# Next head's scores and maximum behind the first values tile in a sparse attention

### What is the reference?

```python
s_s = jnp.einsum('bqghd,bgqkd->bghqk', qblk, kg) * scale      # selected keys
p_s = masked_softmax(s_s, smask)
o_s = jnp.einsum('bghqk,bgqkd->bqghd', p_s, vg)
...
s_w = jnp.einsum('bqghd,bkgd->bghqk', qblk, kwin) * scale     # window of 512 keys
p_w = masked_softmax(s_w, wmask)
o_w = jnp.einsum('bghqk,bkgd->bqghd', p_w, vwin)
...
o = gates[..., 0:1] * o_cmp + gates[..., 1:2] * o_slc + gates[..., 2:3] * o_win
```

### What was edited?

In a step that has tiles beside it, and whose own scores are made, the head's exponential (on VectorE: its inverse) and the first tile now come ahead of the later head's scores (on VectorE: its maximum); the other tiles follow as before. Steps without tiles (head 0 of each job) are as before. ScalarE's own order is the same in both, since it has no part in `score`.

```diff
         for m in range(HEAD_JOBS):
             J, h = divmod(m, HPG)
+            softened, tiles_here = False, beside(J, h)
+            if made > m and tiles_here:
+                soften(J, h)
+                tile(J - 1, *tiles_here.pop(0))
+                softened = True
             while made < HEAD_JOBS and users[made] < m:
                 score(*divmod(made, HPG))
                 made += 1
-            soften(J, h)
-            for n, key in beside(J, h):
+            if not softened:
+                soften(J, h)
+            for n, key in tiles_here:
                 tile(J - 1, n, key)
```

### What did one profiled run look like?

The page is one execution under the profiler, slowest core; times in us unless marked ns, Lnnn a source line. Parts: engine busy times, 40 slices in busy tenths (PEclk is TensorE's granted clock), DMA queues, the critical chain, the costliest instruction groups (busy, mean ns, idle before and its releaser), DMA issues. The chain is left out here.

```text
span 2988.9 us, 36004 instructions
## 1 busy us (share of the span) xinstructions
PE 2803.1 (94%) x13398; PEld 2275.6 (76%) x13398; DVE 1518.2 (51%) x1877; ACT 1372.9 (46%) x2131; POOL 1279.4 (43%) x780
## 2 busy tenths in 40 slices
PE   6999698989899799999999799999998999999998
PEld 5898476767667688888788687788777788887877
DVE  2005687878876554454655311222566455545544
ACT  3233678777865544444443323211354444444332
POOL 1303544443534566665434222111433766664433
PEclk8999799989999999999999899999999999999999
DMA  3102100000005222222545212433644222223553
GB/s 144 43 24 48 30 8 10 6 10 8 24 25 174 78 91 78 82 85 92 196 148 184 99 56 70 156 124 111 223 157 132 78 85 81 82 80 125 191 178 125
DMA packets 122954, 279.39 MB, mean 93 GB/s; under 512 B 41954, under 2 KB 58658, under 8 KB 115746
## 3 DMA queue, kind: packets, MB, share of 16 engines
q1 hardware_dynamic: 122788, 277.18, 27.6%
HBM read 216.39 MB, written 60.75 MB: 93 GB/s over the span
## 5 line engine op out<-in xcount | busy, mean ns | idle before, releaser
L1196 PE MATMUL banks<-seven,up_z_hi 128*128 128x512 f32 x1056 | 327.0, 391 | 9.3 <-ACT up_h_v L1004 8.4
L670 POOL TENSOR_TENSOR ffn_down_w_lo<-ffn_down_raw_w,ffn_down_w_hi 128x1024 fp32r<-128x1024 f32 x88 | 213.5, 2429 | 283.3 <-ACT ffn_down_w_hi L537 283.3
L709 DVE TENSOR_TENSOR ffn_down_p_lo<-ffn_down_raw_p,ffn_down_p_hi 128x512 fp32r<-128x512 f32 x88 | 207.4, 2363 | 184.7 <-ACT ffn_down_p_hi L542 184.6
L2460 DVE TENSOR_TENSOR att_pT_lo<-banks,att_pT_hi 128x512 fp32r<-128x512 f32 (+1 forms) x296 | 201.0, 688 | 78.6 <-ACT att_pT_hi L2349 52.7
L1196 PEld LDWEIGHTS banks<-seven,up_z_hi 128*128 128x128 f32 x1056 | 197.5, 188 | 54.9 <-ACT up_h_v L1004 12.6
L1196 PE MATMUL banks<-seven,up_x_hi 128*128 128x512 f32 x704 | 221.8, 397 | 14.4 <-DVE seven L744 10.6
L836 PE MATMUL banks<-ffn_down_w_hi,ffn_down_p_hi 128*128 128x512 f32 x704 | 217.8, 391 | 6.6 <-DVE up_cg L1159 3.5
L1196 PE MATMUL banks<-seven,up_y_hi 128*128 128x512 f32 x704 | 217.7, 391 | 3.8 <-DVE seven L765 3.8
L2349 ACT ACTIVATE att_pT_hi<-banks 128x512 fp32r<-128x512 f32 (+1 forms) x296 | 174.8, 595 | 96.9 <-PE banks L2543 94.6
L836 PE MATMUL banks<-ffn_down_w_lo,ffn_down_p_hi 128*128 128x512 f32 x704 | 216.8, 389 | 0.0
L836 PE MATMUL banks<-ffn_down_w_hi,ffn_down_p_lo 128*128 128x512 f32 x704 | 216.8, 389 | 0.0
(11 more groups left out here) (336 smaller groups left out, 6923.2 us busy)
## 6 DMA issues: line engine op xcount, KB each, us to landing
up_raw<-in_ffn_w_up SPq DMA_DIRECT2D x44, 1024.0 KB, 4.9
ffn_down_raw_w<-in_ffn_w_down SPq DMA_DIRECT2D x88, 512.0 KB, 3.7
gated<-up_cg SPq DMA_DIRECT2D x44, 512.0 KB, 2.6
ffn_down_raw_p<-gated SPq DMA_DIRECT2D x88, 256.0 KB, 3.8
sg_down_raw_w<-in_sg_w_out SPq DMA_DIRECT2D x32, 512.0 KB, 3.7
out_raw_w<-in_nsa_w_out SPq DMA_DIRECT2D x16, 512.0 KB, 4.4
ffn_down_x<-x_mid SPq DMA_DIRECT2D x16, 512.0 KB, 4.4
v_raw<-in_sg_w_v SPq DMA_DIRECT2D x16, 512.0 KB, 3.7
```

The costliest lines, as they stand in the source:

```text
L670: self.nc.gpsimd.tensor_tensor(self.w_lo[s][:], self.raw_w[j % 2][:], self.w_hi[s][:].bitcast(F32), ALU.subtract).then_inc(self.w_lo_done, 1)
L709: self.nc.vector.tensor_tensor(lo[:], self.p_raw(j), hi[:].bitcast(F32), ALU.subtract).then_inc(self.p_lo_done, 1)
L1196: last = nc.tensor.matmul(self.bank(n, bank), a[:, k, :], self.seven.factor(product, part, k), start=(first and k == 0 and x == 0), stop=( ...
L2460: nc.vector.tensor_tensor(pT_lo[n % 2][0:rows, :], banks[0:rows, 4 + n % 2, :], pT_hi[n % 3][0:rows, :].bitcast(F32), ALU.subtract).then_i ...
```

### How fast was the old version?

| what | value |
|---|---|
| median of 3 runs | 2986.52 us (2977.77 to 2991.31) |
| profiled execution, its own time | 2990.57 us |
| its span | 2988.9 us |
| TensorE matmul busy | 2803.1 us (94%) |
| VectorE, ScalarE, GpSimd busy | 1518.2, 1372.9, 1279.4 us |
| TensorE idle before scores (L2507), 330 to 1080 us | 38.7 us |
| attention, 550 to 600 us: TensorE, VectorE, ScalarE busy of 50 us | 46.59, 42.15, 37.63 us |
| attention, 600 to 650 us: the same, granted clock | 41.77, 37.52, 39.65 us, 0.80 |
| one exponential, one maximum at 640 keys (about 583 to 586 us) | 0.79, 0.81 us |

### Faster or slower?

New time over old: 1.0173, so slower.

The changed kernel took 3036.15 us (median of 4 runs, 3033.71 to 3038.07), the kernel before 2984.2 us beside it: a ratio of 1.0173, 95% interval 1.0156 to 1.019, or 52 us slower.

What follows compares the result with a forecast made beforehand. TensorE was taken to set the attention's pace before, a ScalarE-VectorE loop in wide heads after. Losing 18 us a group, 72 us for four, less 12 us credited, gives 60 us slower: 3047 us, 8 in 10 between 3015 and 3080.

Steps and rivals of the forecast that it cites:

- a loop that runs once a head through ScalarE and VectorE: Wide attention heads: exponential, accumulator read, rounding, low part, maximum and hand-overs, 4.0 us a head at 1024 keys.
- TensorE's order isn't the cause: Attention: loss priced only from VectorE's maximum moved behind the first low part; TensorE's tile-first order only credited, 12 us.
- The premise that the wide maxima were ready early before: Attention before the change: heads' scores and maxima come ahead of the tiles, so they are ready early; no size given.
- its laps from head 1's exponential on: Wide selected jobs: three laps from head 1's exponential to the next job's head 0, 3.9 us more a job.
- The wide selected jobs: Attention, four wide selected jobs of a group: the loop costs them about 15 us a group.
- the lap: Wide heads at 640 keys: 0.80 + 0.2 + 0.60 + 0.69 + 0.82 + 0.15 = 3.3 us a head.
- Hand-overs: Wide heads' loop: waits between engines added to the durations, 0.15 us at 640 keys, an estimated 0.2 at 1024.
- the forecast of three laps: Wide selected job at 1024 keys: three laps take 11.6 us where the trace has 7.7, so 3.9 us more.
- The wide window jobs: Attention, beside six to nine TensorE tiles: only 3 us a group added, for the two with fewest tiles.
- The narrow jobs: Attention heads with maxima made three ahead: no loop there, and a tile ahead of waiting scores fills TensorE.
- the filling: TensorE in the attention: a tile fills waits ahead of scores; 12 of 39 us idle credited.
- Lower clock in the new gaps: Attention: lower granted clock in new gaps, covered by the range of 3015 to 3080 us, not priced apart.

### Why was the prediction right, and where its terms were off?

The prediction was 3047 us (3015 to 3080), slower with a chance of 0.90; measured were 3036.15 us, against 2984.2 before.

**The main cause is a loop that runs once a head through ScalarE and VectorE, and that the moved maximum closes.** It is in the wide heads, those with more than 512 keys (blocks 4 to 7 of each group), whose scores and maxima are made one head ahead. Beside such a head, tiles of the job before are turned on TensorE, rounded on ScalarE (the high part) and subtracted on VectorE (the low part). With the change a wide head's maximum stands on VectorE behind the low part of the first tile. That low part waits for the tile's rounding on ScalarE, the rounding stands behind the exponential of the head before, and the exponential waited for that head's own maximum. Each head from head 1 on then takes 2.86 us at 640 keys (0.79 + 0.61 + 0.61 + 0.85, from start to start), where the three distances before were 1.26, 1.63 and 3.04 us: together 8.58 us, where it was 5.93. The run that shows it cuts one term: with wide maxima over 128 keys only, the changed kernel took 2972.93 us instead of 3036.15, and its lap at 640 keys fell by the 0.53 us that the maximum lost; the same cut in the kernel before saved 5.9 us.

The Trainium skill, Perfetto Trace Analysis, section "Tensor Engine Instruction (MATMUL, LD_WEIGHTS)", says that "ACT/DVE/GPSIMD are strict FIFO". The trace agrees: the maximum that started at 531.33 us had its scores from 529.98 us on, and yet VectorE stood idle until 530.72 us, when it could run the low part ahead of it.

**That TensorE's order isn't the cause** was assumed and is shown: with the maximum moved on VectorE alone, and TensorE as before, the kernel took 3050.48 us, and the wide selected jobs took as long as with the whole change (188.8 and 188.1 us in sum). The other half has a cost of its own, which the prediction didn't price and didn't need: with the scores moved on TensorE alone the kernel took 3031.07 us, but the time was lost in the wide window jobs (207.9 us against 171.2 before), and maxima waited 126.3 us for scores, where with the whole change it was 4.1.

**The premise that the wide maxima were ready early before** held only in part. In the kernel before, the exponential of head 1 waited 0.84 us for its maximum at 640 keys and 1.03 us at 1024, and such waits came to 26.0 us in the attention. The forecast counts its laps from head 1's exponential on, so this wait isn't in its sum.

**The wide selected jobs** were given 15 us a group, 60 us in all; they lost 46.4 us. The loss was put at 3.9 us for each of the four jobs of a group, from laps worked out at 640 and 1024 keys alone. In the first group they lost 2.67, 1.93, 2.60 and 4.35 us (640, 768, 896 and 1024 keys). The two between were not worked out, and at 640 keys the mis-sized term is the lap: 3.3 us was forecast, 2.86 us measured. The forecast added up whole durations. The exponential (0.80) and its accumulator's read (0.2) were put at 1.0 us, but the rounding starts 0.79 us after the exponential: the read starts after 0.69, and the rounding 0.10 behind it. The low part was put at 0.69 us, and the maximum starts 0.61 behind it. Hand-overs were put at 0.15 us; the two that show, rounding to low part and maximum to exponential, are 0.03 and 0.04 us beyond the durations (0.58 and 0.81). The Trainium skill, Perfetto Trace Analysis, section "Optimizing Scalar/DVE Operations", says that the write-acknowledgement part of an instruction's profiled time overlaps with the next instruction; the 0.69 us behind an exponential of 0.80 and the 0.61 us behind a low part of 0.69 agree with it.

At 1024 keys the forecast of three laps was 11.6 us, and 12.1 us were measured in the first group. There the next group's rounding of queries (0.62 us) lies inside the laps, which the forecast left out. In the last group, which has no next one, a lap took 3.58 us and not the 4.0 forecast. So two errors of opposite sign came close to cancelling there.

**The wide window jobs** were given 12 us, and lost 12.0 us, and the agreement is in part luck. The forecast put all of it on the two window jobs of a group that have the fewest tiles beside them. These lost 9.5 us over the four groups, the third lost 4.6, and the fourth, put at nothing as the third was, gained 2.2. That they lose less than the selected jobs was rightly forecast; that this is because TensorE's own work fills most of a lap was argued, and no run takes it apart.

**The narrow jobs**, those with at most 512 keys, were credited 12 us, for waits of TensorE that a tile would fill. In the profiled executions they gained 8.1 us, and with the change in narrow steps only the kernel gained 4.7 us (2977.51 us, ratio 0.9979 to 0.9999). The step that failed here is the filling. With the change in narrow steps only, TensorE's waits ahead of scores did fall by 11.0 us (38.3 to 27.3), but its waits ahead of turned tiles, for GpSimd's scaling, rose by 14.2 (7.2 to 21.4). Much of what was gained is clock. In block 3's selected job of the second group the kernel before waited 1.88 us on TensorE for an exponential, and soon ran at half of the granted clock; with the change a turned tile stood in that gap. Matmuls of that job before, then the stretches' granted clock before and after (the number behind POOL's busy time):

```profile
503.04 0.50 PE L2507 MATMUL banks<-att_k_hi,att_q 128*128 128x512 f32 x1 [1.88 <-ACT att_p_slc L2338]
...
505.01 0.80 PE L2507 MATMUL banks<-att_k_hi,att_q 128*128 128x512 f32 x1
```

```profile
505.00:511.00 6.00, 5.99 (x18) 3.87 (x19) 3.06 (x7) 2.84 (x7) 1.87 (x3) 0.50 0.00 0
```

```profile
514.60:520.00 5.40, 5.07 (x28) 3.12 (x26) 4.68 (x11) 5.34 (x13) 2.07 (x3) 1.00 0.11 24
```

The job took 8.83 us before and 5.41 us after. The granted 0.50 is 1.2 GHz and the granted 1.00 is 2.4 GHz; the Trainium skill, TensorE: Matmul & The Clock Gate, section "What's actually happening", names these two levels, and the 0.80 us of a matmul there against 0.39 to 0.50 at the full clock agrees. Such stretches differ from one execution to the next. The same job in the same order took 6.42 us at the full clock (the kernel before with short wide maxima, three groups of four), and the narrow jobs together took 225.3 us in one execution of the old order and 218.9 in that other one. So the 8.1 us, from one execution each, are little more than that difference.

**Lower clock in the new gaps** was in the range, and it came. In the second group's 1024-key selected job TensorE now waited 3.25 us for a low part, and the mean granted clock of the job was 0.88, where it was 1.00 before; in the first and third group it was 0.88 too, and in the fourth 1.00. The wait, then the clock of the job before and after:

```profile
605.89 0.66 PE L2549 MATMUL banks<-ident,att_p_win 128*128 128x128 f32 x4 [3.25 <-DVE att_pT_lo L2466]
```

```profile
575.42:585.36 9.94, 9.45 (x53) 6.55 (x51) 8.63 (x14) 8.50 (x17) 4.51 (x4) 1.00 0.06 14
```

```profile
596.31:610.62 14.31, 10.98 (x53) 7.71 (x51) 9.55 (x16) 8.61 (x17) 5.55 (x4) 0.88 0.04 10
```

What it cost in time is not shown. Over the whole execution it doesn't stand out: the mean granted clock was 0.972 before and 0.971 after, and in the narrow jobs it was higher than before in three groups of four.

### What carries over to other kernels?

When an operation moves in one engine's queue, follow the new line from it back through the other engines until it meets itself: if it does, the lap's starts, added up, are the least time of one turn, and a turn that was bounded by other work loses the difference. Look at how many turns ahead the operation is made: three ahead, as in the narrow heads here, the same order cost nothing (2977.51 us against 2982.19 beside it); one ahead, as in the wide ones, every turn is at least a lap long. Add up a lap by the distances from start to start, and not by durations with hand-overs on top. When a wait is filled, look at what the filler itself waits for: here the idle time moved from ahead of the scores to ahead of the tile.

### What did the runs show of the hardware?

- The read of the accumulator behind an exponential takes 0.19 us in the profile and about 0.10 us of ScalarE's time here: the exponential starts at 529.32 us and lasts 0.80, the read starts at 530.01, and the rounding starts at 530.11. Without a read between, an operation starts before the end of the one ahead: in the kernel before a rounding starts at 520.26 us and lasts 0.59, and the exponential behind it starts at 520.74.
- A maximum over 640 keys takes 0.81 us, one over 128 keys 0.28 us, and shortening it shortened the lap by exactly the difference, so nothing else hid behind it.
- A wait of 1.88 us on TensorE was followed, about 2 us later, by some 6 us at half of the granted clock. In four groups the same job before took 8.54, 8.83, 7.55 and 6.42 us, behind waits of 2.00, 1.88, 1.86 and 0.92 us, and after 5.12 to 5.41. Against the 6.42 us at the full clock, the clock cost the second group 2.4 us, more than the wait itself. But such a wait doesn't always bring it: with the maximum moved on VectorE alone, a wait of 1.85 us at the same place was followed by no lower clock, and the job took 6.42 us.
